# Keys, gate and scores of a hybrid decoder layer: keys taken token by token, gates from split operands, scores on 128 rows

### Which function is being tuned?

```python
h = rms_norm(x, mix_norm_w)                     # x (1024, 1024)
q_g, k_g, v_g, g_g, gk_lr, q_s, k_s, v_s = jnp.split(h @ w_in, split_points(), axis=-1)
gk = jax.nn.log_sigmoid(gk_lr @ w_gk_up + b_gk) / 16      # rank 16 -> 256 columns
o_g = gla_chunked(q_g, k_g, v_g, gk)            # 4 heads, dk 64, dv 128
o_g = rms_norm(o_g, gla_norm_w) * jax.nn.silu(g_g)
o_s = stick_breaking_attention(q_s, k_s, v_s)   # 8 heads of 64, strictly causal
x = x + jnp.concatenate([o_g, rms_norm(o_s, sb_norm_w)], -1) @ w_out
x = x + memory_cross_attention(rms_norm(x, xattn_norm_w), rms_norm(mem, mem_norm_w))
x = x + swiglu(rms_norm(x, ffn_norm_w))         # d_ff 2816
```

### What does the change do?

- The key stage holds x as the weights and the joint key and rank columns (272 wide) as the moving operand: eight token tiles, 24 matmuls of 272 columns for each block of 128 features, in place of 16 of 512. The key weights land, and are split, for each block by itself.
- The ranks are scaled, split into high, low and the value again (48 rows), and turned on TensorE; the gates are four single matmuls of split operands in place of four float32 ones.
- The decays alone are turned (14 transposes as before), between value tiles 4 and 5, and are multiplied into the keys, which already lie token by feature, on VectorE; two more transposes turn the core's own keys.
- The weights of the values come first; gg, qs and qg go between the value tiles.
- The stick-breaking scores use all 128 rows: GpSimd makes copies of the queries with the other head's 64 rows set to zero.
- In each stick-breaking unit the four value products follow the transposes in one run, in place of two runs with memory products between.

```diff
-PANELS = [("gg", 4), ("qs", 4), ("qg", 2), ("vs", 4), ("vg", 4), ("ks", 4), ("mk0", 4), ("mk1", 4), ("mv0", 4),
+PANELS = [("vs", 4), ("gg", 4), ("qs", 4), ("qg", 2), ("vg", 4), ("ks", 4), ("mk0", 4), ("mk1", 4), ("mv0", 4),
...
-GROUPS = [("kg00", 0), ("kg01", 1), ("kg10", 2), ("kg11", 3), ("gk0", 4), ("gk1", 5), ("gg", 6), ("rb0", 7), ("rb1", 4),
-          ("qs", 5), ("gate00", 0), ("gate01", 1), ("gate10", 2), ("gate11", 3), ("qg", 6)]
-for _t in range(TT):
-    if _t == 1:
-        GROUPS += [("qsT", 4), ("qgT", 5)]
-    if _t == TT - 2:
-        GROUPS += [(f"kT{b}", b) for b in range(4)]
-    GROUPS.append((f"vs{_t}", 7 - _t % 2))
-GROUPS += [("vg", 0), ("y0", 4), ("y1", 5), ("y2", 7), ("y3", 6)]
+GROUPS = [(f"kg{_t}", (7, 6, 0, 1, 2, 3, 4, 5)[_t]) for _t in range(TT)]
+GROUPS += [("vs0", 7), ("vs1", 6), ("lrT0", 4), ("lrT1", 5), ("rb0", 2), ("rb1", 3),
+           ("gate00", 0), ("gate01", 1), ("gate10", 4), ("gate11", 5), ("vs2", 7), ("vs3", 6), ("gg", 2), ("vs4", 7),
+           ("kT0", 0), ("kT1", 1), ("kT2", 3), ("kT3", 4), ("vs5", 6), ("qs", 5), ("vs6", 7), ("qg", 2), ("vs7", 6),
...
+            for both, odd in ((qsThi, qsThi_odd), (qsTlo, qsTlo_odd)):
+                copied = st.mark(pool.tensor_copy(odd[SBD:P], both[SBD:P]))
+                pool.memset(odd[0:SBD].bitcast(F32), 0.0).then_inc(qs_apart, 1)
+                st.settle(copied)
+                pool.memset(both[SBD:P].bitcast(F32), 0.0).then_inc(qs_apart, 1)
...
-            def key_products(k, keys, m, first, last):
-                for hf in range(2):
+            def key_products(k, tokens, keys, first, last):
+
+                for t in range(TT):
                     if first:
-                        pe.wait_ge(x_hi, hf + 1)
-                    for f in range(2):
-                        c, fc, g = slice(hf * HALF, (hf + 1) * HALF), slice(f * P, (f + 1) * P), f"kg{f}{hf}"
-                        ins = pe.matmul(bank(g), keys[:, k, fc], m[:, k, c], start=first, stop=last, skip_group_check=True)
-                        if last:
-                            ins.then_inc(full(g), 1)
-
-            def gate_products(k, m, first, last):
-
-                for hf in range(2):
-                    c, g = slice(hf * HALF, (hf + 1) * HALF), f"gk{hf}"
-                    ins = pe.matmul(bank(g)[0:2 * RANK, :], gkhl[:, k, :], m[:, k, c], start=first, stop=last, skip_group_check=True)
+                        pe.wait_ge(x_hi, 1 + t // 4)
+                    ins = pe.matmul(bank(f"kg{t}")[:, 0:KG], tokens[:, k, t * P:(t + 1) * P], keys[:, k, :], start=first, stop=last,
+                                    skip_group_check=True)
                     if last:
-                        ins.then_inc(full(g), 1)
+                        ins.then_inc(full(f"kg{t}"), 1)
...
-                pe.wait_ge(kgw_hi, k // 2 + 1)
+                pe.wait_ge(kgw_hi, k + 1)
                 if k:
                     pe.wait_ge(x_hi, k + 2)
-                key_products(k, kghi, xhi, k == 0, False)
-                pe.wait_ge(kgw_lo, k // 2 + 1)
-                key_products(k, kglo, xhi, False, False)
-                gate_products(k, xhi, k == 0, False)
+                key_products(k, xhi, kghi, k == 0, False)
+                pe.wait_ge(kgw_lo, k + 1)
+                key_products(k, xhi, kglo, False, False)
                 pe.wait_ge(x_lo, k + 1)
-                key_products(k, kghi, xlo, False, k == KT - 1)
-                gate_products(k, xlo, False, k == KT - 1)
+                key_products(k, xlo, kghi, False, k == KT - 1)
...
+            def ranks_turned():
+
+                pe.wait_ge(consts_ready, 1)
+                pe.wait_ge(lr3_ready, 1)
+                for hf in range(2):
+                    wait_bank(pe, f"lrT{hf}")
+                    for t in range(4):
+                        ins = pe.transpose(bank(f"lrT{hf}")[0:3 * RANK, t * P:(t + 1) * P], lr3[:, 4 * hf + t, :].bitcast(F32), ident[:])
+                    ins.then_inc(full(f"lrT{hf}"), 1)
...
+            def gates():
+                pe.wait_ge(wgu_hi, 1)
+                pe.wait_ge(wgu_lo, 1)
+                for f in range(2):
+                    for hf in range(2):
+                        g = f"gate{f}{hf}"
+                        wait_evacuated(pe, f"lrT{hf}")
+                        wait_bank(pe, g)
+                        pe.matmul(bank(g), wgu_split[:, f * P:(f + 1) * P], lrt[:, hf * HALF:(hf + 1) * HALF], start=True,
+                                  stop=True).then_inc(full(g), 1)
+
+            def decays_turned():
+                pe.wait_ge(decay_ready, 1)
+                for b in range(4):
+                    transposes(f"kT{b}", [gt[:, pr, t * P:(t + 1) * P] for t in range(2 * b, min(2 * b + 2, TT - 1)) for pr in range(2)])
+
+            value_products(0)
+            value_products(1)
+            ranks_turned()
+            rstd_rows()
+            gates()
+            value_products(2)
+            value_products(3)
             own("gg", "gg")
...
+            value_products(4)
+            decays_turned()
+            value_products(5)
...
             own("qs", "qs")
-
-            pe.wait_ge(wgu_landed, 16)
-            for f in range(2):
-                for hf in range(2):
-                    g = f"gate{f}{hf}"
-                    pe.wait_ge(lrt_ready, hf + 1)
...
-                    pe.matmul(bank(g), wgu2[:, f * P:(f + 1) * P], lrt[:, hf * HALF:(hf + 1) * HALF], start=True,
-                              stop=True).then_inc(full(g), 1)
+            value_products(6)
...
-            for t in range(TT):
-                tk = slice(t * P, (t + 1) * P)
-                if t == 1:
-                    wait_evacuated(pe, "qs")
-                    transposes("qsT", [qtok[:, j * P:(j + 1) * P] for j in range(4)])
-                    wait_evacuated(pe, "qg")
-                    transposes("qgT", [qtok[:, 512 + j * P:512 + (j + 1) * P] for j in range(2)])
-                if t == TT - 2:
-                    pe.wait_ge(kdec_ready, 1)
-                    for b in range(4):
-                        decayed_keys(b)
-                token_group("vs", f"vs{t}", bank(f"vs{t}"), lambda k: xhi[:, k, tk], lambda k: xlo[:, k, tk], last_use=t == TT - 1)
+            value_products(7)
+            wait_evacuated(pe, "qs")
+            transposes("qsT", [qtok[:, j * P:(j + 1) * P] for j in range(4)])
+            wait_evacuated(pe, "qg")
+            pe.wait_ge(own_keys, 1)
+            transposes("qgT", [qtok[:, 512 + j * P:512 + (j + 1) * P] for j in range(2)] + [kgt[:, 0, j * P:(j + 1) * P] for j in range(2)])
             own("vg", "vg", last_use=False)
...
-                rows, c = slice(64 * r, 64 * r + 64), slice(hf * HALF, (hf + 1) * HALF)
-                ins = three(bank(f"z{u}"), qsThi[rows, pr, :], qsTlo[rows, pr, :], kshi[rows, pr, c], kslo[rows, pr, c], True, hf == 1)
+                c = slice(hf * HALF, (hf + 1) * HALF)
+                q_hi, q_lo = (qsThi_odd, qsTlo_odd) if r else (qsThi, qsTlo)
+                ins = three(bank(f"z{u}"), q_hi[:, pr, :], q_lo[:, pr, :], kshi[:, pr, c], kslo[:, pr, c], True, hf == 1)
...
-                steps = range(done[u - 1] if u else 6, done[u])
-                middle = steps[len(steps) // 2]
                 if u < UNITS:
                     scores(u)
-                memory_steps(steps[0], middle)
+                memory_steps(done[u - 1] if u else 6, done[u])
                 if 3 <= u < UNITS + 3:
                     turned(u - 3)
                 if 5 <= u:
-                    values(u - 5, range(0, 2))
-                memory_steps(middle, done[u])
-                if 5 <= u:
-                    values(u - 5, range(2, 4))
+                    values(u - 5)
...
+            high("vs")
             squares(0, 4)
-            high("gg")
+            for t in range(1, TT, 2):
...
+                act.wait_ge(kt_made, t + 1)
+                act.activation(ktokhi[:, t, :], kgt[:, t + 1, :], ACT.Identity).then_inc(kt_hi, 1)
...
+            def decayed(t):
+                g, tile = f"kT{t // 2}", kgt[:, t + 1, :]
+                wait_full(dve, g)
+                dve.scalar_tensor_tensor(out=tile, in0=tile, scalar=rstd_sq[:, t + 1:t + 2], in1=bank(g)[:, (t % 2) * 256:(t % 2 + 1) * 256],
+                                         op0=ALU.mult, op1=ALU.mult).then_inc(kt_made, 1)
...
+            def decayed_low(t):
+                wait_full(dve, "kT3")
+                dve.wait_ge(kt_hi, t + 1)
+                ins = dve.tensor_tensor(ktoklo[:, t, :], kgt[:, t + 1, :], ktokhi[:, t, :].bitcast(F32), ALU.subtract)
...
-            dve.tensor_tensor(gt[:, :, 0:PRIOR], gt[:, :, 0:PRIOR], kg[:, :, P:SEQ], ALU.mult).then_inc(kdec_ready, 1)
```

More of the change, by code:

```diff
@@ L42 @@
 PRIOR = SEQ - P
+KG = 256 + RANK
 WARM_UP = 10
@@ L75, in piece_of, with released @@
     return FIRST[name] + j
+def released(p):
+    return (FIRST["vg"] - 1, 1, p) if p < FIRST["vs"] + 4 else (p, 0, p)
 def slots(n, extensions):
```

(188 more changed lines are left out.)

54 lines of the change are left out of this document (21 added, 33 removed), and 1 row of the table GROUPS.

### What does the profiler show before the change?

One profiled execution on the slowest core, in us unless ns is written; L12 is line 12 of the kernel. 1 busy time (PEld: TensorE's weight loads), 2 busy tenths in 40 slices (PEclk: granted clock), 3 DMA queues, 4 the chain that ended last, 5 costly groups with the idle time before them and its releaser, 6 DMA issues.

```text
span 423.1 us, 5570 instructions; the slowest of 8 cores (419.1 to 423.1 us)
## 1 busy us (share of the span) xinstructions
PE 411.2 (97%) x2042; PEld 333.2 (79%) x2042; DVE 280.3 (66%) x336; ACT 252.0 (60%) x385; POOL 2.1 (1%) x13
## 2 busy tenths in 40 slices
PE   6999999999999999999999999998999999999996
PEld 5777878888898797777677788876888888888884
DVE  1734896704422354526999982679767999998875
ACT  3767997434522205034755668794778797877762
POOL 2000000000000000000000000000000000000000
PEclk9999989999999999999999999999999999999999
DMA  7999991051342231039510322999659999999991
GB/s 202 324 334 343 324 330 41 2 149 43 109 126 77 96 100 50 0 149 273 175 50 2 110 91 51 285 326 348 248 185 267 338 340 342 314 331 340 341 316 52
DMA packets 23689, 83.84 MB, mean 198 GB/s; under 512 B 2768, under 2 KB 3056, under 8 KB 23536
## 3 DMA queue, kind: packets, MB, share of 16 engines
q1 hardware_dynamic: 23664, 83.49, 60.5%
HBM read 82.96 MB, written 0.52 MB: 197 GB/s over the span
## 4 chain that ended last, share of the span: by engine, by line
PE 85%; DMA 7%; DVE 3%; ACT 2%; issue 2%; SPq 0%; DVEq 0%; ACTq 0%
PE ps_all L469 24%; PE ps_all L471 22%; PE ps_all L470 21%; PE ps_all L520 6%; DMA raw<-weights 5%; PE ps_all L504 4%; PE ps_all L708 3%; PE ps_all L528 2%; DVE wlo L1183 2%; DMA kgraw<-w_kg 1%; ACT whi L864 1%; PE ps_all L647 1%; PE ps_all L566 1%; PE ps_all L797 1%; DMA xn<-x_n 1%
## 5 line engine op out<-in xcount | busy, mean ns | idle before, releaser
L1183 DVE TENSOR_TENSOR wlo<-raw,whi 128x1024 fp32r<-128x1024 f32 x128 | 151.7, 1219 | 27.2 <-ACT whi L864 25.9
L864 ACT ACTIVATE whi<-raw 128x1024 fp32r<-128x1024 f32 x118 | 119.8, 1056 | 16.7 <-DMA raw<-weights 16.6
L469 PE MATMUL ps_all<-whi,hTb_hi 128*128 128x512 f32 x104 | 41.0, 394 | 0.8 <-ACT whi L864 0.7
L471 PE MATMUL ps_all<-wlo,hTb_hi 128*128 128x512 f32 x104 | 40.6, 390 | 0.0
L470 PE MATMUL ps_all<-whi,hTb_lo 128*128 128x512 f32 x104 | 40.5, 389 | 0.0
L469 PE MATMUL ps_all<-whi,xhi 128*128 128x512 f32 (+1 forms) x96 | 37.6, 392 | 0.0
L470 PE MATMUL ps_all<-whi,xlo 128*128 128x512 f32 (+1 forms) x96 | 37.3, 388 | 0.0
L471 PE MATMUL ps_all<-wlo,xhi 128*128 128x512 f32 (+1 forms) x96 | 37.2, 388 | 0.0
L469 PE MATMUL ps_all<-whi,mhi 128*128 128x512 f32 x64 | 28.7, 448 | 0.0
L469 PE MATMUL ps_all<-xhi,whi 128*128 128x512 f32 x64 | 26.0, 406 | 0.0
L471 PE MATMUL ps_all<-wlo,mhi 128*128 128x512 f32 x64 | 25.2, 393 | 0.0
(11 more groups left out here) (215 smaller groups left out, 799.5 us busy)
## 6 DMA issues: line engine op xcount, KB each, us to landing
raw<-weights SPq DMA_DIRECT2D x128, 512.0 KB, 13.7
xn<-x_n SPq DMA_DIRECT2D x15, 512.0 KB, 10.9
xraw<-x_t SPq DMA_DIRECT2D x7, 512.0 KB, 11.2
kgraw<-w_kg SPq DMA_DIRECT2D x4, 272.0 KB, 10.2
xn<-mem_n SPq DMA_DIRECT2D x2, 512.0 KB, 12.6
mraw<-mem_t SPq DMA_DIRECT2D x1, 1024.0 KB, 6.0
xraw<-x_t SPq DMA_DIRECT2D x2, 256.0 KB, 4.5
xres<-x_n SPq DMA_DIRECT2D x1, 512.0 KB, 5.9
```

The source lines that it names most:

```text
L469: pe.matmul(dst, s_hi, m_hi, start=first, stop=False, skip_group_check=True)
L471: return pe.matmul(dst, s_hi, m_lo, start=False, stop=last, skip_group_check=True)
L864: act.activation(w_hi_of(p)[:], raw[RAW_SLOT[p][0]][:], ACT.Identity).then_inc(hi_made["act"], 1)
L1183: dve.tensor_tensor(w_lo_of(p)[:], raw[RAW_SLOT[p][0]][:], w_hi_of(p)[:].bitcast(F32), ALU.subtract).then_inc(lo_made["dve"], 1)
```

### How long did it take before?

| what | value |
|---|---|
| time, median of 2 runs (lowest to highest) | 440.44 us (423.72 to 457.17) |
| the profiled execution's own time | 424.82 us |
| its span on the slowest core | 423.1 us (cores 419.1 to 423.1) |
| TensorE matmul busy | 411.2 us, 97% |
| TensorE weight load busy | 333.2 us, 79% |
| VectorE busy | 280.3 us, 66% |
| ScalarE busy | 252.0 us, 60% |
| mean granted TensorE clock, by core | 0.991 to 0.996 of full speed |
| DMA | 83.84 MB, mean 198 GB/s |
| share of the last-ending chain | TensorE 85%, DMA 7%, VectorE 3%, ScalarE 2% |

### What was predicted before the run?

TensorE was taken to bound the kernel where the change acts (97% busy): 424.3 us less 7.1 us in the front end and 4.7 us in stick-breaking gives 412.5 us, range 406 to 421 us.

### What happened to the run time?

Change in run time: -1.3%.

| what | before | changed |
|---|---|---|
| time, median (lowest) | 425.1 us (423.72), 10 runs | 420.19 us (418.39), 11 runs |
| ratio to before | | 0.9872, 95% interval 0.9847 to 0.9898 |
| spans of the eight cores, profiled run | 419.1 to 423.1 us | 413.3 to 418.4 us |
| stick-breaking part (first scores to the turning of gout), by core | 56.4 to 56.5 us | 54.2 to 55.4 us |
| state sums begin, by core (middle) | 111.4 to 112.9 us (112.2) | 106.9 to 110.5 us (109.3) |

A forecast was written before the change was run, and what follows sets the result against it.

The forecast's parts named there:

- The key stage, 5 us less, and the first keys 0.5 us earlier: Key stage: 128 matmuls at 0.23 us become 192 at about 0.127 us, minus 5.0 us; smaller first transfer starts TensorE 0.5 us sooner.
- Gates 2.7 us less, transposes 1.1 us more: Front end: float32 gates of 3.63 us become four single matmuls of 0.9 us; ten further transposes add 1.1 us.
- The decay chain (gates, logarithm, scans) would be just in time, and no new wait went into the sum: Gates to decayed keys: took some 25 us, new order leaves about 22 us before the transposes; expected just in time.
- The stick-breaking part, 4 to 5 us less: Stick-breaking: fewer changes between 64-row and 128-row products save 0.3 us per unit, 16 units, minus 5 us; 4 to 5 kept.
- the lead that I saw at the end of the part: Stick-breaking's last unit: VectorE finishes its last product at 248.67 us, TensorE turns it near 256 us, a lead to use up.
- the estimate of 0.3 us for a unit: Stick-breaking: uniform rows and runs of values take 0.3 us less per unit, over 16 units.
- The rest would shift unchanged: State sums, projections and FFN: same work, should shift; weight loads shift too, as TensorE frees their slots.

### Why was the prediction right in direction and wrong in size?

The forecast was 412.5 us (minus 2.8%, 74% for over 2% faster); the change measured 420.19 us, ratio 0.9872. The stated range of 406 to 421 us held the time, near its upper end. Two things failed: no wait was counted for the operands that a shorter key stage would need earlier, and the gain in the stick-breaking part was put at 4.7 us where 1.1 to 2.2 us came. It was luck that the miss is not larger, as the key stage gave 3.5 us more than forecast.

**Main cause.** The key stage became 9 us shorter, but the row norms, which the rank transposes behind it need, were not ready earlier; they came later, at 47.7 us on the slowest core against 43.5 us before. The value weights are now transferred ahead of all token tiles, so ScalarE squares the first tile at 34.5 us where it did at 24.7 us, and its squares and copies take some 10 us from there; this reading of the traces was not tested by moving the tiles. The norms were a limit before the change already: five of the eight cores stood 1.0 to 3.8 us for them, and only the slowest core, the one that the forecast was read from, and one other did not stand at all. Between the key stage's end at 31.2 us and the norms TensorE had two value tiles, 11 us of work for 16.5 us. It stood 4.7 us, at first for VectorE to empty a key bank (the PSUM bank that the first value tile needs), and then stepped at 0.43 us instead of 0.23 us for 13 matmuls, 2.6 us more. With the key banks emptied first, the wait at them fell to 0.2 us on the core read and a wait of 6.7 us stood before the rank transposes instead; ratio 0.9891, no gain. Buffers of their own for the last four token tiles changed nothing either (ratio 0.9853, 0.9797 to 0.991). With both of these edits, a third value tile ahead of the transposes (and another ahead of the turned decays) and the low parts of the weights of vg (the values of the linear-attention heads) made by VectorE ahead of those of the queries, the norms still at 47.7 us, the kernel took 416.07 and 417.24 us, ratio 0.9779 (0.9744 to 0.9815), and the state sums began at 104.2 us on the middle core instead of 109.3 us. Of these 5.1 us, 2.7 us were there before the low parts of vg were moved (middle core at 106.6 us, one run), and 2.4 us came with them, more than the 1.5 us that TensorE had been seen to wait there; as these are positions of single executions, the split between the two is rough.

**The key stage, 5 us less, and the first keys 0.5 us earlier.** Right in mechanism, too small in size: 192 matmuls took 24.9 us where 128 took 31.5 us, and they began 2.3 us sooner. Part of the difference is the clock, which the forecast had left out: granted 0.95 over this stage before and 1.00 after. The first transfer of keys carries half the bytes of the old one, and I had given that too little.

**Gates 2.7 us less, transposes 1.1 us more.** Right: the gates took 1.12 us against 3.63 us, and eight of the ten further transposes 0.87 us. Unforeseen was that before, right behind the float32 gates, the clock fell to half on four of the eight cores, the slowest among them, which had not stood at all: there the 256-column matmuls stepped at 0.21 us in place of 0.12 us from 57 to 60.3 us, some 1.4 us. In the changed kernel no core has a fall there. On the slowest core 9.0, 2.5 and 1.4 us won against 1.1, 7.3 and 1.5 us (inside vg, below) lost leave 3.0 us, where 2.6 us were seen up to the state sums.

**The decay chain (gates, logarithm, scans) would be just in time, and no new wait went into the sum.** The chain was judged rightly: the decays were ready at 72.8 us and TensorE turned them at 75.4 us. The failing step was to put nothing in for any other wait. The forecast tested whether the decays came before their use, and did not test in the same way the norms, which stand one step ahead in the chain and hang on transfers, nor the banks of the keys. In their place the changed kernel showed a wait of 2.2 to 5.1 us for a key bank on every core, with the clock fallen behind it on five, and the norms ready too late for that wait to be worth anything if it went alone.

**The stick-breaking part, 4 to 5 us less.** Mis-sized: it gave 2.2 us on cores with a full clock and 1.1 us on others; with this part put back as it was, the kernel took 422.53 us, ratio 0.9905 (0.987 to 0.994), against 0.9872 (0.9847 to 0.9898) with it. The cost of a change of shape is real. The Trainium skill, page "TensorEngine Tiling (Array Packing)", section "Key Properties", says that changing the tiling mode drains TensorE; the traces agree, with a step of 0.32 us out of the 64-row products where the same step took 0.23 us with 128 rows. But VectorE was full here (busy 39.4 of the 40 us from 200 to 240 us), and the lead that I saw at the end of the part was not there in its middle: TensorE ran up to the low keys of the third head pair and waited 1.9 us at 217 us. The forecast took the lead from the last unit alone. Without that wait TensorE's list was 4.1 us shorter (0.26 us for each unit), so the estimate of 0.3 us for a unit was near, and what failed was to count it nearly whole. That the low keys set this wait is read from the timeline; no edit removed it.

**The rest would shift unchanged.** Right on most cores, where both kernels take 75.3 us from the first of the FFN's down products to the last; on the slowest it was 77.7 us against 76.6 us before, for which no cause was looked for. A wait of 1.5 us inside vg was new and not foreseen; with VectorE making vg's low parts ahead of the turned queries it was gone.

The sum of the middle cores: 2.9 us won up to the state sums, 0.7 us from there to the scores, 1.1 to 2.2 us in the stick-breaking part, 5.3 us in all with 1.7 us for the last, and 1.28% of 425.1 us is 5.4 us. The fit is partly chance: taken directly, the middle core was 5.8 us ahead at the turning of gout, and the middle span is 4.8 us shorter.

### What carries over to other kernels?

When a stage on the bounding engine gets shorter, list every operand that the next stages need, with the time at which it is ready in the trace before, and compare all of them with the new times of use, transfers first; the most suspicious chain isn't always the one that is late. An engine's wait that one edit removes may come up again a few microseconds on, if a second operand is due at the same time: read when that one is ready before mending the first. Where it can't come earlier, move independent work in front of its use; here that and the reorderings that went with it took the ratio from 0.9872 to 0.9779.

### What did the runs show of the hardware?

A short wait costs more than its length. In the changed kernel, windows of TensorE on core 7 and then core 2 (stretch, busy us, clock, DMA share, GB/s):

```profile
31.00:45.00 14.00, 9.32 (x31) 0.76 0.73 231
...
206.00:215.00 9.00, 9.00 (x59) 1.00 0.21 70
215.00:222.00 7.00, 5.12 (x32) 1.00 0.00 0
```

```profile
31.00:45.00 14.00, 11.35 (x54) 1.00 0.90 292
...
206.00:215.00 9.00, 7.12 (x44) 0.98 0.00 0
215.00:222.00 7.00, 7.00 (x38) 0.79 0.01 2
```

Core 7 waited 4.7 us in the first stretch, and the clock fell to half for a part of it; core 2 waited 2.6 us there and kept the full clock, yet lost it after a wait of only 1.9 us in the stick-breaking part, where core 7 kept it. Five of the eight cores had a fall in the first stretch, the slowest core among them, and the cores of this execution spread over 5.1 us. The Trainium skill, page "TensorE: Matmul & The Clock Gate", section "What's actually happening", says that TensorE's clock is 1.2 GHz when idle and 2.4 GHz under activity, with nothing between; the steps of 0.43 and 0.23 us, not quite double, agree with these two levels. A standing TensorE is not needed for the lower one, though: in the kernel before, core 7 was busy all the time and had a mean of 0.90 in the stretch with the float32 gates:

```profile
45.00:60.00 15.00, 15.00 (x69) 0.90 0.99 330
```

Its steps were at half clock right behind the gates, from 57 to 60.3 us, and so were those of cores 3, 5 and 6; the other four cores, with the same gates, kept the full clock behind them, and what decides between them was not tested.

The arrival of the same transfers differed by core: in one execution with the token tiles in buffers of their own, core 4 had its norms at 44.3 us and core 2 at 48.3 us. What sets this difference between cores was not tested.
